# Weight tiles that land where their low parts will stand, the first keys in three sweeps, and new orders

### What is the reference?

```python
u = rmsnorm(h, g_mix[i])
proj = jnp.einsum('bsd,de->bse', u, w_in[i])
mq, mk, mv, dq, dk, dv, z = jnp.split(proj, offsets, axis=-1)
...
m_out = moba_attention(to_heads(mq), to_heads(mk), to_heads(mv), cos, sin)
...
d_out = diff_attention(dq, dk, dv, lam, g_subln[i], lambda_init, cos, sin)
...
y = jnp.concatenate([m_out, d_out], axis=-1) * jax.nn.silu(z)
h = h + jnp.einsum('bse,ed->bsd', y, w_out[i])
pe = jnp.einsum('bsk,kd->bsd', p[i], w_ple[i])
gate = jax.nn.sigmoid(jnp.einsum('bsd,de->bse', rmsnorm(h, g_ple[i]), w_ple_gate[i]))
h = h + gate * pe
...
return rmsnorm(h, g_final)
```

### What does the change do?

A load now writes into the place where the tile's low part will stand (12 low places and 11 high places, and later the space of the split activations), and VectorE subtracts in place; a load waits for TensorE to have used the tile that had its place. For the first four blocks of the first keys, TensorE does high by high for all four token groups, then high by low, then low by high, each with its own waits. GpSimd raises the token means to their power before it looks up which rows of x to gather, not after. The lists of loads and uses, and the steps of TensorE, ScalarE and VectorE, stand in new orders; the diff shows part of those.

```diff
-ORDER = tiles("k00 k01 k02 q00 k03 q01 q02 q03 k10 z00 z01 k11 z02 k12 z03 k13 q10 q11 q12 q13 z10 z11 z12 x00 x01 x02 x03 z13 "
-              "v00 v01 v02 v03 v10 v11 out00 v12 out01 v13 out10 out11 ple00 out02 out12 out03 out13 ple10 gate10 "
-              "gate00 gate11 gate01 gate02 gate03 gate12 gate13")
-USES = tiles("k00 k01 k02 q00 q01 q02 q03 k03 k10 z00 z01 z02 z03 k11 q10 q11 q12 q13 k12 k13 z10 z11 z12 z13 x00 x01 "
-             "x02 x03 v00 v01 v02 v03 v10 v11 out00 v12 v13 out10 out01 out11 ple00 out02 out03 out12 out13 ple10 gate10 "
+LOADS = tiles("k00 k01 k02 q00 k03 q01 q02 q03 k10 z00 z01 k11 z02 k12 z03 k13 q10 q11 q12 q13 z10 z11 z12 x00 x01 x02 "
+              "x03 z13 v00 v01 v02 v03 v10 v11 out00 v12 out01 v13 out10 out11 ple00 out02 out12 out03 out13 gate00 gate10 "
+              "gate01 gate11 ple10 gate02 gate03 gate12 gate13")
+USES = tiles("k00 k01 k02 q00 q01 q02 q03 k03 z00 k10 z01 z02 z03 k11 q10 q11 q12 q13 k12 k13 z10 z11 z12 z13 x00 x01 "
+             "x02 x03 v00 v01 v02 v03 v10 v11 v12 v13 out00 out10 out01 out11 out02 out12 out03 out13 ple00 ple10 gate10 "
              "gate00 gate11 gate01 gate02 gate03 gate12 gate13")
 NT = len(USES)
...
+def used_count(kind, n, c=0):
+
+    return USES.index((kind, n, c)) + 1
+
+
+def places(count, first_late):
+
+    free = [0] * count + [used_count("v", 1, i // 2) for i in range(first_late, KT, 2)]
+    place, freed = [], []
+    for tile in LOADS:
+        i = free.index(min(free))
+        place.append(i)
+        freed.append(free[i])
+        free[i] = used_count(*tile)
+    return place, freed
+
+
+LOW_PLACE, LOW_FREED = places(NL, 0)
+HIGH_PLACE, HIGH_FREED = places(NH, 1)
+
+
 def landed(j):
 
-    return sum(i > 1 and LOADS[i] not in TOKENS for i in range(j % RAW, j + 1, RAW))
-
-
-def used_count(kind, n, c=0):
-
-    return USES.index((kind, n, c)) + 1
+    return sum(i > 1 and LOADS[i] not in TOKENS and LOW_PLACE[i] == LOW_PLACE[j] for i in range(j + 1))
 
 
 def build_program(nc, x_t, x_own, p_t, w_all, g_mix, g_ple, g_subln, g_final, lams, rope, mask_in, consts, out):
...
+        with nc.sbuf_tensor("landing", [P, NORMS + NL * TILE], f32) as landing:
+            pass
+        store = sb("store", [P, NORMS + (NL + NH) * TILE], f32r)
+        with nc.sbuf_tensor("late_landing", [P, KT, TILE], f32) as late_landing:
+            pass
         usplit = sb("usplit", [P, KT, 2, SEQ], f32r)
         uown = sb("uown", [P, KT, 2, OWN], f32r)
-        ring = sb("ring", [P, RING, 2, TILE], f32r)
...
-        def split_slot(j):
-
-            if LOADS[j] in IN_U:
-                i = IN_U.index(LOADS[j])
-                return uslots[:, i, 0, :], uslots[:, i, 1, :]
-            r = IN_RING.index(LOADS[j]) % RING
-            return ring[:, r, 0, :], ring[:, r, 1, :]
-
-        def slot_free(j):
-
-            if LOADS[j] in IN_U:
-
-                i = IN_U.index(LOADS[j])
-                return used_count("v", 1, i)
-            before = IN_RING.index(LOADS[j]) - RING
-            return used_count(*IN_RING[before]) if before >= 0 else 0
-
-        def row_pair(j):
-
-            return ring[:, IN_RING.index(LOADS[j]) % RING, :, :]
+        def low_part(j):
+
+            i = LOW_PLACE[j]
+            return halves[:, i, :] if i < NL else late[:, 2 * (i - NL), :]
+
+        def high_part(j):
+
+            i = HIGH_PLACE[j]
+            return halves[:, NL + i, :] if i < NH else late[:, 2 * (i - NH) + 1, :]
+
+        def low_high(j):
+
+            i, k = LOW_PLACE[j], NL + HIGH_PLACE[j]
+            return halves[:, i:k + 1:k - i, :]
 
         def row_block(j, k):
 
-            return [part[:, k * COLS:(k + 1) * COLS] for part in split_slot(j)]
+            return [part[:, k * COLS:(k + 1) * COLS] for part in (high_part(j), low_part(j))]
 
         def pt_of(u):
             return ptsplit[:, (u // 2 if u < CU else u - 2) % 4, :, :, :]
 
-        def free_raw(engine, j):
-
-            if j == RAW:
-                engine.wait_ge(w0_lo, 2)
-            elif j > RAW:
-                engine.wait_ge(w_lo, j - RAW)
+        def raw(j):
+
+            i = LOW_PLACE[j]
+            return landing[:, NORMS + i * TILE:NORMS + (i + 1) * TILE] if i < NL else late_landing[:, 2 * (i - NL), :]
 
...
-                free_raw(sp, j)
-                sp.dma_start(raw[:, j % RAW, :], w_all[j]).then_inc(raw_in[j % RAW], 16)
+                if LOW_FREED[j]:
+                    sp.wait_ge(tile_used, LOW_FREED[j])
+                sp.dma_start(raw(j), w_all[j]).then_inc(raw_in[LOW_PLACE[j]], 16)
 
...
+            def sweeps(banks, kt, w_h, w_l):
+
+                for t in range(ST):
+                    if t == 0:
+                        if kt < 2:
+                            pe_eng.wait_ge(w0_hi, kt + 1)
+                        elif kt == 2:
+                            pe_eng.wait_ge(w1_hi, 1)
+                        else:
+                            pe_eng.wait_ge(w_hi, 1)
+                    if t == 0 or (kt == 0 and t == 2):
+                        pe_eng.wait_ge(u_hi, kt + 2 if kt else 1 + t // 2)
+                    mm(banks[t][:, :], usplit[:, kt, 0, t * P:(t + 1) * P], w_h, start=kt == 0, stop=False)
+                for t in range(ST):
+                    if t == 0:
+                        if kt < 2:
+                            pe_eng.wait_ge(w0_lo, kt + 1)
+                        elif kt == 2:
+                            pe_eng.wait_ge(w1_half, 1)
+                        else:
+                            pe_eng.wait_ge(w_lo, 1)
+                    mm(banks[t][:, :], usplit[:, kt, 0, t * P:(t + 1) * P], w_l, start=False, stop=False)
+                for t in range(ST):
+                    if t == 0 or (kt == 0 and t == 2):
+                        pe_eng.wait_ge(u_lo, kt + 2 if kt else 1 + t // 2)
+                    last = mm(banks[t][:, :], usplit[:, kt, 1, t * P:(t + 1) * P], w_h, start=False, stop=False)
+                return last
+
             def project(banks, j, kt, ready, done):
 
                 w_h, w_l = row_block(j, kt % 2)
+                if banks is KBANK[0] and kt < 4:
+                    last = sweeps(banks, kt, w_h, w_l)
+                    if kt % 2:
+                        last.then_inc(tile_used, 1)
+                    return
...
-                both = row_pair(tile_number("v", 0, c))
+                both = low_high(tile_number("v", 0, c))
...
@@ -617,116 +652,116 @@
             keys(0, 4)
             turn_table()
             keys(0, 5)
+            own_chunk(0, 0)
             token_sums()
-            own_chunk(0, 0)
+            keys(0, 6)
             own_chunk(0, 1)
-            keys(0, 6)
             own_chunk(0, 2)
             own_chunk(0, 3)
             keys(0, 7)
             keys(1, 0)
+            own_turn(0)
+            own_chunk(1, 0)
+            turn_keys(0)
             keys(1, 1)
-            turn_keys(0)
-            own_chunk(1, 0)
-            own_turn(0)
+            turn_keys(1)
+            score(0)
             keys(1, 2)
             own_chunk(1, 1)
+            score(1)
+            turn_keys(2)
             own_chunk(1, 2)
             own_chunk(1, 3)
-            turn_keys(1)
-            score(0)
             keys(1, 3)
-            score(1)
-            turn_keys(2)
             keys(1, 4)
+            score(2)
+            turn_pair(0)
+            turn_keys(3)
             own_chunk(2, 0)
             own_chunk(2, 1)
             own_chunk(2, 2)
             own_chunk(2, 3)
-            score(2)
-            turn_pair(0)
-            turn_keys(3)
+            score(3)
             keys(1, 5)
-            score(3)
             keys(1, 6)
             keys(1, 7)
             turn_pair(1)
             own_chunk(3, 0)
             own_chunk(3, 1)
-            own_turn(2)
+            own_chunk(3, 2)
             weigh_tokens(0, 0)
...
                 else:
-                    act.wait_ge(raw_in[j % RAW], 16 * landed(j))
-                if slot_free(j):
-                    act.wait_ge(tile_used, slot_free(j))
+                    act.wait_ge(raw_in[LOW_PLACE[j]], 16 * landed(j))
+                if HIGH_FREED[j]:
+                    act.wait_ge(tile_used, HIGH_FREED[j])
                 if LOADS[j] in TOKENS:
                     act.wait_ge(x_rstd, 1)
...
+            x_lo(0)
             first_lo(0)
-            x_lo(0)
             x_lo(1)
+            x_lo(2)
             first_lo(1)
-            x_lo(2)
             x_lo(3)
+            x_lo(4)
             second_lo(0)
-            x_lo(4)
             square_sum(1)
+            second_lo(1)
+            weights_lo(2)
             x_lo(5)
             x_lo(6)
-            second_lo(1)
-            weights_lo(2)
+            lambda_sums()
             square_sum(2)
             square_sum(3)
-            lambda_sums()
+            square_sum(4)
+            weights_lo(3)
+            square_sum(5)
             x_lo(7)
             x_lo(8)
-            square_sum(4)
-            weights_lo(3)
```

(299 more changed lines are left out.)

53 lines of the change are left out of this document (24 added, 29 removed).

### What does the profiler show before the change?

One profiled execution on the slowest core, in us unless ns is written; L12 is line 12 of the kernel. 1 busy time (PEld: TensorE's weight loads), 2 busy tenths in 40 slices (PEclk: granted clock), 3 DMA queues, 4 the chain that ended last, 5 costly groups with the idle time before them and its releaser, 6 DMA issues.

```text
span 158.4 us, 2172 instructions; the slowest of 8 cores (154.9 to 158.4 us)
## 1 busy us (share of the span) xinstructions
PE 143.0 (90%) x735; PEld 116.4 (73%) x735; DVE 126.5 (80%) x219; ACT 111.3 (70%) x186; POOL 17.3 (11%) x24
## 2 busy tenths in 40 slices
PE   6499998999999999799969999999999999999900
PEld 5278876887778887688759889888878898756800
DVE  0248989947969774998599899989798899998991
ACT  3359988528685857876597979777866991777461
POOL 3000000752000003063000000000400000003010
PEclk9959999999999999999999999999999999999995
DMA  6889987799757995308879366976968947360003
GB/s 140 155 287 367 289 300 233 232 259 281 190 193 181 279 254 194 119 11 219 293 223 300 149 180 217 217 271 223 336 199 172 337 175 248 95 188 0 4 0 66
DMA packets 10330, 32.00 MB, mean 202 GB/s; under 512 B 1424, under 2 KB 1872, under 8 KB 10320
## 3 DMA queue, kind: packets, MB, share of 16 engines
q1 hardware_dynamic: 9376, 29.14, 59.9%
q0 software_dynamic: 576, 2.10, 4.6%
q10 hardware_dynamic: 368, 0.63, 2.3%
HBM read 31.60 MB, written 0.26 MB: 201 GB/s over the span
## 4 chain that ended last, share of the span: by engine, by line
PE 37%; DMA 22%; DVE 15%; issue 9%; ACT 8%; POOL 3%; SPq 2%; POOLq 0%; DVEq 0%; ACTq 0%
DMA raw_all<-in_w_all 18%; DVE ring L1126 5%; DMA raw_all<-in_w_all,rows_at 5%; PE kb L349 3%; PE kb L355 3%; PE kb L352 3%; PE vb L355 3%; PE vb L352 3%; PE vb L349 3%; PE pair L411 3%; ACT ring L753 3%; DVE xsum L1340 3%; DVE usplit L1398 2%; POOL rms L1585 1%; PE pair L447 1%
## 5 line engine op out<-in xcount | busy, mean ns | idle before, releaser
L1126 DVE TENSOR_TENSOR ring<-raw_all,ring 128x1024 fp32r<-128x1024 f32 x40 | 48.1, 1216 | 6.8 <-ACT ring L753 6.7
L753 ACT ACTIVATE ring<-raw_all 128x1024 fp32r<-128x1024 f32 x40 | 41.5, 1057 | 13.8 <-DMA raw_all<-in_w_all 12.4
L349 PE MATMUL vb<-ring,usplit 128*128 128x512 f32 x32 | 13.0, 407 | 0.0
L447 PE MATMUL pair<-ring,uown 128*128 128x512 f32 x32 | 12.8, 401 | 0.0
L349 PE MATMUL kb<-ring,usplit 128*128 128x512 f32 x32 | 12.6, 393 | 0.2 <-DVE xsum L1155 0.2
L355 PE MATMUL vb<-ring,usplit 128*128 128x512 f32 x32 | 12.5, 391 | 0.0
L448 PE MATMUL pair<-ring,uown 128*128 128x512 f32 x32 | 12.5, 391 | 0.0
L352 PE MATMUL vb<-ring,usplit 128*128 128x512 f32 x32 | 12.5, 390 | 0.0
L355 PE MATMUL kb<-ring,usplit 128*128 128x512 f32 x32 | 12.5, 390 | 0.0
L352 PE MATMUL kb<-ring,usplit 128*128 128x512 f32 x32 | 12.5, 389 | 0.0
L1618 POOL DMA_INDIRECT raw_all<-in_w_all,rows_at x4 | 5.4, 1341 | 31.0 <-DVE ring L1126 30.4
(11 more groups left out here) (241 smaller groups left out, 385.6 us busy)
## 6 DMA issues: line engine op xcount, KB each, us to landing
raw_all<-in_w_all SPq DMA_DIRECT2D x48, 512.0 KB, 4.9
arena<-in_x_t SPq DMA_DIRECT2D x7, 256.0 KB, 9.1
raw_all<-in_w_all SPq DMA_DIRECT2D x2, 256.0 KB, 8.8
raw_all<-in_w_all ACTq DMA_DIRECT2D x1, 264.0 KB, 5.5
arena<-in_x_t SPq DMA_DIRECT2D x2, 128.0 KB, 5.5
raw_all<-in_w_all ACTq DMA_DIRECT2D x1, 256.0 KB, 6.7
mask<-in_mask_in SPq DMA_DIRECT2D x1, 256.0 KB, 4.4
rope_r<-in_x_own SPq DMA_DIRECT2D x1, 256.0 KB, 7.6
```

Of the source, the lines that this page charges most:

```text
L349: mm(banks[t][:, :], u_h, w_h, start=kt == 0, stop=False)
L447: mm(o[:, :], left, w_h, start=first, stop=False)
L753: A(split_slot(j)[0], raw[:, j % RAW, :], ACT.Copy).then_inc(w_hi, 1)
L1126: V_.tensor_tensor(lo, raw[:, j % RAW, :], hi.bitcast(f32), ALU.subtract).then_inc(w_lo, 1)
```

### How fast was the old version?

| | us |
|---|---|
| time, median of 3 runs (lowest to highest) | 171.8 (171.34 to 173.09) |
| the profiled execution's own time | 160.24 |
| its span, slowest core (core 2) | 158.4 |
| PE busy in the span | 143.0 (90%) |
| DVE busy | 126.5 (80%) |
| ACT busy | 111.3 (70%) |
| median span of the two dies | 157.0 and 156.9 |

### Faster or slower?

Run time went down by 2.8%.

The change makes the kernel faster: the ratio of its time to that of the kernel before is 0.9715, with a 95% interval of 0.9654 to 0.9776. Ten runs of it had a median of 156.57 us. The ratio leaves out runs in which the cores of one die showed a lower clock; most runs of the kernel before were of that kind (its median of 171.8 us too), and its others took 160.6 and 160.8 us. The gain is thus 0.0285 x 160.7 = 4.6 us.

A forecast was written before the change was run, and what follows sets the result against it. The prediction took TensorE to bound the kernel, with its matmul count unchanged. From 171.8 us it took 2.1 us of idle time, with nothing at the start and 0 for the tail, giving 169.7 us, range 166.5 to 172.8 us.

The forecast's parts named there:

- Two thirds of 3.2 us of idle time go, 2.1 us: TensorE's idle time inside the run, in four later stretches after the start: two thirds of 3.2 us to go, -2.1 us.
- Nothing happens at the start: Start of the run: no gain expected; the 2.15 us wait for landing data stays, with a slow clock behind it.
- The three sweeps: First keys: they ask for low halves later, but TensorE hardly waited for them there; no gain expected.
- Orders and early power help: Middle of the run: new orders, and power no longer behind the row search, within the -2.1 us; no separate size.
- The tail stays: After the last matmul: change left at 0.
- The feared other side: Last x pieces about 1 us later, VectorE's order costs TensorE another 1 us: 173.8 us; slower by over 1%: 0.16.

### Why was the prediction right, and where its sizes were off?

The time was forecast to fall by 2.1 us of 171.8 (1.2%); it fell by 2.85%. The direction and the place were right, the size was less than half of what came.

**The main cause, shown.** Before, a load could start only when VectorE had made the low part of the tile four places ahead. A tile took 4.9 us (median) from its issue to its landing, and between 20 and 100 us ScalarE stood and waited 9.2 us for plain tiles and TensorE idled 2.9 us. Of these, 1.2 us were one wait, for the sum of x over the tokens, which the new places left standing. With only the places changed (a load waits for TensorE's use of an old tile), ScalarE's waits fell to 1.2 to 2.3 us per core, TensorE's idle time fell to 1.1 us, nearly all of it that sum, and the kernel took 0.9748 of the time before. With the wait for VectorE put back on those same places and lists, four tiles ahead, it took 0.9979, and six tiles ahead 0.9807, both on another chip with a lower clock. How far the loads may run ahead of VectorE thus sets most of the gain. That a late tile reaches TensorE by late steps in the lists of ScalarE and VectorE is read from the waits. The whole change takes 0.9715.

**"Two thirds of 3.2 us of idle time go, 2.1 us": right in kind, mis-sized.** This is the term that failed. All of the idle time in the middle went: 2.8 us in the mean of the cores. And idle time was not its full price. On two cores of the kernel before, the wait of 1.8 us for the sum of x was followed by a fall of the clock. Its stretches on core 0 before:

```profile
24.00:26.00 2.00, 0.34 (x2) 0.00 (x0) 1.79 (x4) 1.89 (x3) 0.00 (x0) 1.00 0.88 274
26.00:28.00 2.00, 1.82 (x12) 1.73 (x13) 2.00 (x3) 1.07 (x2) 1.58 (x2) 1.00 0.57 197
28.00:30.00 2.00, 2.00 (x6) 1.57 (x6) 1.44 (x3) 1.06 (x1) 1.66 (x4) 0.52 0.82 209
30.00:32.00 2.00, 2.00 (x7) 1.53 (x7) 1.22 (x1) 0.00 (x0) 1.78 (x3) 0.63 0.81 299
```

The column after POOL is the clock: 0.52 is next to the lower of its two levels, 1.2 GHz. There eight matmuls took 3.4 us, started 0.43 us apart instead of 0.23, so 1.6 us more were lost in a stretch where TensorE counts as fully busy. The forecast looked at one core that had no such fall. In the kernel after, no core's clock falls there. But such a fall is not certain. With only the places changed, the same wait took 2.4 us on core 5, and its clock stayed:

```profile
26.00:28.00 2.00, 1.06 (x9) 1.09 (x10) 1.90 (x3) 1.70 (x4) 1.34 (x2) 1.00 0.99 351
28.00:30.00 2.00, 2.00 (x9) 1.60 (x9) 2.00 (x2) 1.16 (x2) 1.86 (x2) 1.00 1.05 354
```

The Trainium skill, "TensorE: Matmul & The Clock Gate", section "HAM oscillation — how this bites in real kernels", describes TensorE falling to half clock when it waits for data; the rows of core 0 agree, those of core 5 don't show it.

The mean of the last matmul's end moved by 4.1 us. Of that, 2.8 us are idle time, 2 x 1.6 / 8 = 0.4 us this clock, 0.5 us lie behind project_heads (55.3 us before, 54.8 after), and the start gives 0.6 back. About 1 us more lies between the first keys and project_heads, and most of it is a price of the waits too. The last matmul of 512 columns before a wait counts as busy for 0.39 us (its end is modelled in the trace), where in a full stream the next one starts 0.23 us behind. TensorE stood still 5.75 times per core in this part before and 1.25 times after, which makes an estimate of 0.6 us (those of 256 columns counted likewise). The other 0.4 us stay unassigned.

**"Nothing happens at the start": missed, against the gain.** The first five blocks of keys end 0.6 us later in the mean of the cores (22.5 instead of 21.9 us), and on two cores at 24.8 and 24.7 us, where the latest before was 23.3 us. ScalarE on core 3, kernel after:

```profile
11.14 0.63 ACT L974 ACTIVATE store<-landing 128x512 fp32r<-128x512 f32 x1 [1.60 <-DMA landing<-in_w_all]
11.68 0.61 ACT L969 ACTIVATE store<-landing 128x512 fp32r<-128x512 f32 x1
```

L974 is the high part of the second tile's first half, and the new order puts it ahead of that of the first tile's second half (L969). ScalarE waited for the second tile's half, which landed at 11.1 us, while the half of the first tile had landed at 7.7 us. TensorE, which needs the first tile, idled 3.2 us; its clock was 0.59 in the 4 us behind. This was read from the trace, not tried by itself. The two cores are the slowest of the profiled execution (154.8 and 154.7 us, the others 151.4 to 153.3), so it does reach the end. The three sweeps, forecast at nothing, show nothing in the time: without them the kernel took 0.9719.

**"Orders and early power help": shown in part, and they hang together.** The new orders with all else bring 0.3% over the places alone, inside the intervals; in the traces the wait for the sum of x is gone with them and the last matmul ends 1.0 us earlier. With the row search ahead of the power again the whole took 0.9839: VectorE's new list makes the scales, which need the power, ahead of the seventh tile's low part. With the old wait for VectorE the new orders took 1.1474.

**"The tail stays": right**, 8.3 and 8.5 us. **The feared other side**, later pieces of x and an order of VectorE that makes TensorE wait, did not come. Nine or ten tiles were on their way at once where it had been four or five, but the last piece of x landed at 16.4 us in the mean of the cores (before: 16.5), and from 20 to 100 us TensorE waits for VectorE at most 0.3 us on a core.

### What carries over to other kernels?

Ask for each load which engine's step frees its place, and whether that engine is itself full and works through a fixed list. A load that such an engine frees only a few tiles ahead closes a ring: late tile, late step, late next load. Landing the data where one of its results will stand takes that engine out of the ring, here with 23 tile places instead of 22. And an order of steps can fit one depth of loads only (with the old wait for VectorE, the new orders took 18% longer than without it): choose the depth first, then the order, and count the clock that may be lost behind a wait with the wait.

### What did the runs show that was not expected?

- Tiles take longer from issue to landing in the faster kernel (median 8.9 us instead of 4.9), as more of them are on their way at once, and it doesn't matter here. The Trainium skill, "DMA: Bandwidth & Descriptors", gives about 2 us as one transfer's fixed cost in its section "Latency and other measured facts"; both medians of these 512 KB tiles lie well above it.
- One extra wait in the list of loads cost 2.4% in the old orders (0.9748 to 0.9979, on two chips) and 18% in the new ones (0.9715 to 1.1474).
- The first matmuls on real data start at different times on the eight cores of the same program: between 5.2 and 7.5 us in the kernel before, between 5.3 and 6.9 us after.
